# Router chain of a mixture-of-experts layer: raw rows transposed, turned logits, early ranks of tile 0, fp32 gather by feature block

**Profiler page.** One profiled execution on the slowest core, in us unless ns is written; L12 is line 12 of the kernel. 1 busy time (PEld: TensorE's weight loads), 2 busy tenths in 40 slices (PEclk: granted clock), 3 DMA queues, 4 the chain that ended last, 5 costly groups with the idle time before them and its releaser, 6 DMA issues.

```text
span 1107.9 us, 13511 instructions
## 1 busy us (share of the span) xinstructions
PE 1022.7 (92%) x5135; PEld 388.8 (35%) x5135; DVE 284.0 (26%) x620; ACT 107.8 (10%) x217; POOL 30.2 (3%) x28
## 2 busy tenths in 40 slices
PE   7999999999999999999999999999999999999987
PEld 4754445333333332332323333333322333233322
DVE  2241353332222222222122221222222221222213
ACT  2022211100000100000000000000000000000000
POOL 1510100000000000000000000000000000000000
PEclk9999998999999999999999999999999999999999
DMA  9952275999999999999999999999999999999996
GB/s 304 389 234 77 76 319 196 423 421 421 421 421 422 422 422 422 422 422 422 421 422 422 423 422 422 421 422 422 423 422 422 421 422 423 422 422 421 421 423 268
DMA packets 65031, 425.44 MB, mean 384 GB/s; under 512 B 6864, under 2 KB 7888, under 8 KB 15760
## 3 DMA queue, kind: packets, MB, share of 16 engines
q1 hardware_dynamic: 65008, 425.13, 93.4%
HBM read 424.06 MB, written 1.05 MB: 384 GB/s over the span
## 4 chain that ended last, share of the span: by engine, by line
PE 48%; DMA 32%; SPq 17%; issue 1%; DVE 1%; ACT 0%; POOLq 0%; DVEq 0%
DMA ring<-in_w_down 29%; PE bank L1363 19%; SPq L405 10%; PE bank L1386 7%; SPq L414 7%; PE bank L1041 5%; PE bank L1332 3%; PE bank L1065 3%; PE bank L1244 3%; PE bank L1325 2%; DMA ring<-in_w_gate_up 2%; PE bank L1356 1%; PE bank L1376 1%; PE bank L1083 1%; PE bank L1337 1%
## 5 line engine op out<-in xcount | busy, mean ns | idle before, releaser
L1363 PE MATMUL bank<-ring,area 128*64 128x512 f32 x2048 | 458.8, 596 | 13.0 <-DMA ring<-in_w_gate_up 13.0
L1386 PE MATMUL bank<-ring,area 128*64 128x512 f32 x1024 | 242.3, 601 | 51.3 <-DMA ring<-in_w_down 51.3
L1363 PEld LDWEIGHTS bank<-ring,area 128*64 128x64 f32 x2048 | 136.6, 136 | 294.3 <-issue 222.8
L952 DVE TENSOR_TENSOR h<-h,bank 128x512 f32<-128x512 f32 x128 | 81.9, 681 | 261.9 <-PE bank L1332 261.9
L1386 PEld LDWEIGHTS bank<-ring,area 128*64 128x64 f32 x1024 | 66.4, 136 | 223.7 <-issue 116.7
L938 DVE TENSOR_SCALAR area<-bank 128x512 f32<-128x512 f32 x32 | 22.1, 691 | 218.8 <-PE bank L1363 218.8
L906 DVE TENSOR_TENSOR area<-bank,table 128x512 f32<-128x512 f32 x32 | 22.1, 691 | 218.0 <-PE bank L1325 218.0
L1332 PE MATMUL bank<-area 64*128 64x512 f32 x256 | 72.0, 640 | 0.8 <-ACT area L634 0.8
L1041 PE MATMUL bank<-ring,xT 128*128 128x512 f32 (+1 forms) x128 | 56.1, 574 | 7.3 <-DMA ring<-in_w_in 6.7
L1325 PEld LDWEIGHTS bank<-area 128*128 128x128 bf16 x792 | 45.4, 99 | 27.5 <-issue 26.0
L1325 PE MATMUL bank<-area 128*128 128x128 bf16 x792 | 51.2, 222 | 1.4 <-DVE area L891 1.4
(11 more groups left out here) (166 smaller groups left out, 387.2 us busy)
## 6 DMA issues: line engine op xcount, KB each, us to landing
ring<-in_w_gate_up SPq DMA_DIRECT2D x256, 1024.0 KB, 26.6
ring<-in_w_down SPq DMA_DIRECT2D x127, 1024.0 KB, 26.5
ring<-in_w_in SPq DMA_DIRECT2D x10, 1024.0 KB, 15.8
ring<-in_w_out SPq DMA_DIRECT2D x4, 1024.0 KB, 15.4
ring<-in_mixer_table SPq DMA_DIRECT2D x1, 1136.0 KB, 19.0
xT<-in_xT SPq DMA_DIRECT2D x2, 544.0 KB, 4.9
ring<-in_w_in SPq DMA_DIRECT2D x2, 512.0 KB, 5.9
h<-in_x SPq DMA_DIRECT2D x1, 1024.0 KB, 9.5
```

The lines of the kernel that those rows point to most:

```text
L952: V.tensor_tensor(o, o, bank[b + j][:], ALU.add).then_inc(add_sb, 1)
L1363: ins = T.matmul(bank[f][CAP * j:CAP * (j + 1), :], lhs, src[:, c0:c0 + 512], start=False, stop=(k == KT - 1))
L1386: ins = T.matmul(o[CAP * j:CAP * (j + 1), :], lhs, src[:, i * D + j * 512:i * D + (j + 1) * 512], start=(c == 0 and i == 0), stop=(c == 3 ...
```

**Old kernel.**

- median of 3 runs: 1109.95 us (1109.54 to 1110.4)
- profiled execution: 1109.74 us, span in the trace 1107.9 us
- busy PE, DVE, ACT, POOL: 92%, 26%, 10%, 3% of the span
- HBM read: 424.06 MB, mean 384 GB/s
- chain that ended last: PE 48%, DMA 32%, SyncE's queue 17%

**Computes.**

```python
h = h + mixed @ w_out
xf = _rms_norm(h, norm_ffn_g)                       # (256, 1024)
logits = xf @ router_w + router_b                   # (256, 32)
top_vals, top_idx = lax.top_k(logits, 4)
gate_w = jax.nn.softmax(top_vals, axis=-1)
combine = jnp.einsum('tk,tke->te', gate_w, jax.nn.one_hot(top_idx, 32))
for e in range(32):
    gu = xf @ w_gate_up[e] + b_gate_up[e]           # (.., 2048)
    gate = jnp.minimum(gu[:, :1024], 7.0)
    up = jnp.clip(gu[:, 1024:], -7.0, 7.0)
    y = ((up + 1.0) * gate * jax.nn.sigmoid(1.702 * gate)) @ w_down[e] + b_down[e]
    moe = moe + combine[:, e:e + 1] * y
h = h + moe
```

**Patch.** The rows of `h` are transposed as they are, without waiting for their norm, and the feature gain is multiplied into the router's weights once, early. The logits are computed turned (experts on partitions, tokens along the row), in four groups of partitions that take two feature tiles each; they are copied to SBUF, and one matmul against a 0/1 matrix turns them back and sums the groups. The norm of a row is applied to its logits together with the bias. ScalarE writes the scaled rows `xr`, and only the gather reads them. Tile 0 is chosen and ranked before tile 1's last half of `h` is added; the ranks of both tiles have banks of their own. The split in three bf16 parts is gone, and the gather is two fp32 matmuls a feature tile. For expert 0 the gather goes feature tile by feature tile (`gather_one`, `take_one`), two ahead of the first chunk and one more behind each of the chunks after it, instead of four at a time. The first bias product is issued ahead of the ranks, the transposes of the gate matrix between chunks of expert 0, and counts of semaphores follow. The last two matmul pairs use other banks.

The diff, cut to its core (left out are declarations of semaphores, changed counts in the loop over experts, and changed banks at the end):

```diff
--- before.py
+++ after.py
@@ -247,8 +248,8 @@
         xa = gr.rearrange("p a b -> p (a b)")
 
         m = Views(area, 0, 9216)
-        xs = [m.take(P, NT, D, dt=BF16) for _ in range(3)]
-        sel = m.take(P, NT, 2 * CAP, dt=BF16)
+        lt = m.take(P, NT, P)
+        sel = m.take(P, NT, 2 * CAP)
         gsel = m.take(P, NT, P)
         selT = m.take(P, NT, P)
         xg_low = [m.take(P, KT // 2, 2 * CAP) for _ in range(2)]
...
@@ -340,6 +342,7 @@
 
         block = ctx.enter_context(nc.Block())
 
+        LOGIT_BANKS, RANK_BANKS, TOTAL_BANK = (0, 7), (1, 3), 2
         KR_BANKS, QR_BANKS = (0, 1, 7, 4), (2, 3, 0, 4)
         ATT_BANKS = (2, 3, 0, 2)
         MIXT_BANKS, OUT_BANKS, HT_BANKS = (4, 7, 3, 2), (5, 6, 7, 4), (3, 2, 5, 6)
@@ -598,22 +602,17 @@
 
             def squares(t):
                 act.wait_ge(h_ready, t + 1)
+                act.wait_ge(mixT_ps, 2 * NT)
                 S.activation(xr[:, t, :], h[:, t, :], ACT.Square, accum_out=sso[:, t:t + 1]).then_inc(sq_done, 1)
 
-            def high_part(t):
-                act.wait_ge(xf_ready, t + 1)
-                S.copy(xs[0][:, t, :], xr[:, t, :]).then_inc(high_sb, 1)
-
-            def middle_part(t):
-                act.wait_ge(low_ready, 2 * t + 1)
-                S.copy(xs[1][:, t, :], xr[:, t, :]).then_inc(high_sb, 1)
+            def normalise(t):
+                act.wait_ge(rstd_ready, POWERS - 1 + t)
+                S.activation(xr[:, t, :], h[:, t, :], ACT.Copy, scale=sso[:, t:t + 1]).then_inc(xf_ready, 1)
 
             squares(0)
-            high_part(0)
+            normalise(0)
             squares(1)
-            middle_part(0)
-            high_part(1)
-            middle_part(1)
+            normalise(1)
             for t in range(NT):
                 act.wait_ge(nmax_ready, t + 1)
                 S.activation(eexp[:, t, :], lx[:, t, 0:E], ACT.Exp, bias=nmax[:, t:t + 1]).then_inc(e_exp, 1)
@@ -697,6 +696,9 @@
             dve.wait_ge(ld_tab, 16)
             rstd_wait()
             V.tensor_tensor(ssx2[:], ssx[:], ssx[:], ALU.mult).then_inc(rstd2_ready, 1)
+            V.tensor_tensor(wr, wr, spread_cols(g_ffn, KT, E), ALU.mult).then_inc(wr_ready, 1)
+            for j in range(3):
+                link(V.memset(limits[:, j:j + 1], CAP * (j + 1) + 0.5))
 
@@ -829,71 +831,86 @@
                 return V.tensor_tensor(h[:, t, j * 512:(j + 1) * 512], h[:, t, j * 512:(j + 1) * 512],
                                        bank[OUT_BANKS[2 * t + j]][:], ALU.add)
 
-            def normalise_h(t):
+            def variance_h(t):
                 dve.wait_ge(sq_done, 2 + t)
                 variance(sso[:, t:t + 1], D)
-                rstd_wait()
-                V.tensor_scalar(xr[:, t, :], h[:, t, :], sso[:, t:t + 1], None, ALU.mult).then_inc(xf_ready, 1)
 
             def take_hT(t):
 
                 for q in range(2):
                     dve.wait_ge(xfT_ps, 2 * t + q + 1)
-                    V.tensor_tensor(xT[:, 4 * q:4 * q + 4, t * P:(t + 1) * P], four(bank[HT_BANKS[2 * t + q]][:]),
-                                    spread_cols(g_ffn[:, 4 * q:4 * q + 4], 4, P), ALU.mult).then_inc(xfT_sb, 1)
-
-            def rest(t):
-
-                dve.wait_ge(high_sb, 2 * t + 1)
-                V.tensor_tensor(xr[:, t, :], xr[:, t, :], xs[0][:, t, :], ALU.subtract).then_inc(low_ready, 1)
-
-            def low_part(t):
-                dve.wait_ge(high_sb, 2 * t + 2)
-                V.tensor_tensor(xs[2][:, t, :], xr[:, t, :], xs[1][:, t, :], ALU.subtract).then_inc(low_ready, 1)
+                    V.tensor_copy(xT[:, 4 * q:4 * q + 4, t * P:(t + 1) * P], four(bank[HT_BANKS[2 * t + q]][:])).then_inc(xfT_sb, 1)
+
+            def take_logits(t):
+
+                dve.wait_ge(logit_ps, 2 * t + 1)
+                V.tensor_copy(lt[:, t, :], bank[LOGIT_BANKS[t]][:, 0:P]).then_inc(lt_sb, 1)
 
             def choose(t):
 
-                dve.wait_ge(logit_ps, t + 1)
-                link(V.tensor_tensor(lx[:, t, 0:E], bank[(0, 7)[t]][:, 0:E], tab("br"), ALU.add))
+                dve.wait_ge(logit_ps, 2 * t + 2)
+                link(V.scalar_tensor_tensor(lx[:, t, 0:E], bank[LOGIT_BANKS[t]][:, 2 * P:2 * P + E], sso[:, t:t + 1], tab("br"),
+                                            ALU.mult, ALU.add))
                 link(V.max(top8[:], lx[:, t, 0:E]))
                 link(V.tensor_copy(rep8[:, 0:4], top8[:, 0:4]))
-                V.tensor_scalar(nmax[:, t:t + 1], top8[:, 0:1], -1.0, None, ALU.mult).then_inc(nmax_ready, 1)
                 link(V.match_replace(lrep[:, t, :], rep8[:], lx[:, t, :], BIG))
                 V.tensor_scalar(mask[:, t, :], lrep[:, t, 0:E], BIG, None, ALU.is_equal).then_inc(mask_ready, 1)
+                V.tensor_scalar(nmax[:, t:t + 1], top8[:, 0:1], -1.0, None, ALU.mult).then_inc(nmax_ready, 1)
+
+            def take_rank(t):
+
+                dve.wait_ge(mask_ready, t + 1)
+                dve.wait_ge(rank_ps, t + 1)
+                link(V.scalar_tensor_tensor(rank[:, t, 0:E], bank[RANK_BANKS[t]][:, 0:E], 1.0, mask[:, t, :], ALU.add, ALU.mult))
+
+            def sel_tile(e, t):
+
+                for c in range(2):
+                    ins = V.tensor_scalar(sel[:, t, c * CAP:(c + 1) * CAP], iota1[:, 0:CAP], rank[:, t, bass.ds(e + c, 1)],
+                                          None, ALU.is_equal)
+                return ins
+
+            def make_pick(e):
+                V.tensor_copy(pick, expert[0:96, bass.ds(e, 1)].broadcast_to([96, CAP])).then_inc(pick_ready, 1)
+
+            def xg_part(c, k):
+
+                return (xg_low[c] if k < 4 else xg_high)[:, k % 4, :]
+
+            def take_one(k, b, n):
+
+                dve.wait_ge(head_ps, n)
+                V.tensor_scalar(xg_part(0, k), bank[b][:, 0:P], g_ffn[:, k:k + 1], None, ALU.mult).then_inc(head_sb, 1)
 
             dve.wait_ge(out_ps, 1)
             link(add_mix(0, 0))
             add_mix(0, 1).then_inc(h_ready, 1)
-            normalise_h(0)
+            take_hT(0)
+            variance_h(0)
+            make_pick(0)
+            V.memset(over[:, 2:3], 0.0).then_inc(gu_read, 1)
             dve.wait_ge(out_ps, 2)
             link(add_mix(1, 0))
-            take_hT(0)
+            take_logits(0)
+            rstd_wait()
+            choose(0)
             dve.wait_ge(chunk_used, PRE)
             add_mix(1, 1).then_inc(h_ready, 1)
-            rest(0)
-            normalise_h(1)
-            low_part(0)
+            take_rank(0)
+            sel_tile(0, 0)
             take_hT(1)
-            choose(0)
-            rest(1)
+            variance_h(1)
+            take_logits(1)
+            rstd_wait()
             choose(1)
-            low_part(1)
-
-            dve.wait_ge(mask_ready, NT)
-            dve.wait_ge(rank_ps, 1)
-            for t in range(NT):
-                link(V.scalar_tensor_tensor(rank[:, t, 0:E], bank[1][:, t * E:(t + 1) * E], 1.0, mask[:, t, :], ALU.add, ALU.mult))
+            take_rank(1)
+            sel_tile(0, 1).then_inc(sel_ready, 1)
 
             def make_sel(e):
 
-                for c in range(2):
-                    for t in range(NT):
-                        ins = V.tensor_scalar(sel[:, t, c * CAP:(c + 1) * CAP], iota1[:, 0:CAP], rank[:, t, bass.ds(e + c, 1)],
-                                              None, ALU.is_equal)
+                for t in range(NT):
+                    ins = sel_tile(e, t)
                 ins.then_inc(sel_ready, 1)
@@ -905,13 +922,13 @@
             def take_xg(dst, h0):
                 V.tensor_tensor(dst, four(bank[4][:]), spread_cols(g_ffn[:, h0:h0 + 4], 4, 2 * CAP), ALU.mult).then_inc(xg_sb, 1)
 
-            make_sel(0)
-            make_pick(0)
-            link(V.tensor_reduce(over[:, 3:4], bank[1][:, 2 * E:3 * E], X, ALU.max))
-            for j in range(3):
-                link(V.tensor_scalar(over[:, j:j + 1], over[:, 3:4], CAP * (j + 1) + 0.5, None, ALU.is_gt))
+            dve.wait_ge(rank_ps, 3)
+            link(V.tensor_reduce(over[:, 3:4], bank[TOTAL_BANK][:, 0:E], X, ALU.max))
+            link(V.tensor_scalar(over[:, 0:3], limits[:], over[:, 3:4], None, ALU.is_lt))
             link(V.tensor_reduce(over[:, 4:5], over[:, 0:3], X, ALU.add))
             V.tensor_scalar(rounds_i[:], over[0:1, 4:5], 1.0, None, ALU.add).then_inc(rounds_ready, 1)
+            take_one(0, 4, 1)
+            take_one(1, 7, 2)
 
             dve.wait_ge(e_exp, NT)
@@ -975,21 +994,19 @@
                     make_sel(e + 3)
 
             with dve.Fori(0, rounds) as r:
-                dve.wait_ge(xg_ps, r * E + 1)
-                take_xg(xg_low[0], 0)
-                dve.wait_ge(xg_ps, r * E + 2)
-                take_xg(xg_high, 4)
+                for k in range(2, KT):
+                    take_one(k, (4, 7)[k % 2], r * KT + (k + 1))
                 make_sel(2)
                 activate(r * E, r * ROUND_CH + base, r * PER_ROUND + (PRE + HEAD))
@@ -1246,17 +1263,25 @@
 
             def transpose_h(t):
 
```

(200 more changed lines are left out.)

6 lines of the change are left out of this document (2 added, 4 removed).

**Forecast.** The prediction took the end to stand a fixed distance behind the weight stream's restart, set by expert 0's first chunk. That chunk 5.5 us earlier, against 0.5 us for bubbles, gave 1105.0 us, range 1102.6 to 1107.4.

**Effect.** About level: a run takes 0.25% less time than it did.

| | before | changed |
|---|---|---|
| median | 1110.40 us (1109.33 to 1111.62) | 1107.69 us (1106.55 to 1108.72) |
| ratio to the kernel before, 95% interval | 1 | 0.9975 (0.9968 to 0.9983) |
| span of the profiled execution | 1107.9 us | 1105.2 us |

The change makes the kernel 2.7 us faster, where 5.4 us had been forecast (from the 1110.4 us of these runs to 1105.0; 4.95 us from the 1109.95 us measured earlier). The time lies 0.3 us outside the stated range.

What follows compares the result with a forecast made beforehand.

Steps and rivals of the forecast that it cites:

- The DMA engines are full from 400 us on, PE's work there is hidden, and the tail behind the last load stays: Later experts: DMA full at 422 GB/s, longer fp32 gathers, under half a microsecond each, hidden under the stream; tail unchanged.
- The chain up to the first chunk gets 5.5 us shorter: Router path to expert 0's first gate-up chunk: that chunk would end near 174.3 us against 179.86, 5.5 us earlier.
- The end stands a fixed distance behind the moment of the restart: Weight stream, stopped at 168 to 170 us: the change is worth what it brings expert 0's first chunk forward, 5.5 us.
- 0.5 us for bubbles, as a gather stands between chunks: Expert 0's gate-up chunks: a block gather now between them costs 0.5 us, set against the 5.5 us gain.
- The way to a slower end: First expert: fp32 gathers and DVE's six small evictions at half clock free slots later, giving 1113 us; chance of slower 0.05.

**Why half of the forecast gain did not arrive.**

The main cause: the change brings the first gate-up chunk of expert 0 5.5 us forward, but it puts six gathers of a feature tile between the chunks, so that from the second chunk on ring slots come free every 2.51 us instead of every 1.72, and the chunk whose slot the DMA engines come to wait for, expert 1's first, starts only 2.1 us earlier (194.83 against 196.94 us). The stream keeps no stock of free slots, and loses from 192 to 204 us 2.7 us of the 5.4 that it had won. With these gathers left out (and the gather ahead of expert 1 cut, and its bias selection made early) the kernel took 1104.61 us, 5.6 below the one before, and the stretch from 198 to 204 us ran at 416 GB/s instead of 273. Of the missing 2.7 us the gathers between the chunks alone account for 2.1: with the other two edits kept and these gathers in place the kernel took 1106.72 us.

Step by step:

- *The DMA engines are full from 400 us on, PE's work there is hidden, and the tail behind the last load stays.* Right. The stream ran at 422 GB/s from 400 to 1090 us before and after. The fp32 gathers took 2.05 us instead of 1.51 an expert, 0.54 more, where under half a microsecond had been put, and with 22 of them cut to an eighth, which took 27 us off PE, the kernel still took 1107.96 us. From the last three down chunks' start to the end of the span it was 12.9 us before (1094.97 to 1107.9) and after (1092.34 to 1105.2).
- *The chain up to the first chunk gets 5.5 us shorter.* Right, nearly to the tenth, with luck in its last link: turning of tile 1's raw rows at 164.03 (forecast 164.3), mask at 168.6 (168.8), selection at 169.8 (170.0), first chunk from 171.96 (171.8) to 174.4 (174.3). The last link had been put as one gather of 0.9 us and its scaling, 1.8 us together. In fact PE ran both early gathers ahead of the chunk, 2.05 us from 169.98 to about 172.0, and the first tile's scaling (0.35 us, done at 171.56) ran beside the second; the two sums happen to agree. The clock was low there as assumed: PE stood still until 169.98 but for two short products, the granted clock of the next two us was 0.50, and the first chunk took 2.46 us instead of 1.94.
- *The end stands a fixed distance behind the moment of the restart.* Wrong as a rule. With two gathers moved ahead of the first chunk the restart came 2.1 us later than in the changed kernel, and the kernel took 1107.99 us, only 0.3 more. What fits the runs better is the largest of all releases, each less the time of one transfer (1 MB / 422 GB/s = 2.49 us) for every chunk in the queue ahead of it. Before, the loads into the first, second and ninth slot were issued at 179.9, 183.2 and 198.9 us; less 0, 2.5 and 19.9 us that is 179.9, 180.7 and 179.0. So even there the second release, behind a gather of four feature tiles, weighed a little more than the first, and the rule held roughly because from then on slots came free every 1.72 us. After the change the first weighs 174.5 and the ninth 196.8 - 19.9 = 176.9. The difference between the largest is 3.8 us, where 2.7 were measured: the reckoning names the slot that holds the stream, and 1.1 us of its size stay open. With no gathers between the chunks the first release, 174.7, was the largest (the ninth weighed 191.0 - 19.9 = 171.1), 6.0 us below the 180.7 of the kernel before, where 5.6 were measured.
- *0.5 us for bubbles, as a gather stands between chunks.* This is the term that failed: it was named, but put at 0.5 us, less than the 0.79 us that a single gather adds, and not summed over six. Six gathers add 0.79 us each to the 1.72 us of a chunk, 4.7 us by the eighth chunk, and the transposes of the gate matrix 0.2, against one gather that added 1.6 us between chunks before: 3.3 us, which is what is gone of the first chunk's 5.4 us by expert 1's. By the gain that did not arrive the term was worth 2.7 us instead of 0.5, and leaving out the gathers alone gave back 2.1.
- *The way to a slower end* (gathers and small evictions that starve the first expert at half clock) named the right place, but not its size: VectorE's evictions of 0.35 us never kept PE waiting, and in the profiled execution the clock was back at full before the second chunk.

The forecast could have found it: in the timeline before, the seven chunks at 1.72 us and the 5.3 us from the end of expert 0's last chunk (193.4) to the end of expert 1's first (198.7) were there to be added up. That pause, gather, spread, bias product and one chunk, releases nothing. It was bridged before by the stock that the faster chunks had built up, and not after. It does not shrink by cutting PE's work alone: with the gather in it down from 2.05 to 0.49 us, PE waited 1.47 us for VectorE, which selects the bias row only behind the activation, and the kernel took 1107.26 us.

The Trainium skill, in "DMA: Bandwidth & Descriptors", section "Anatomy of one DMA — SWDGE (gpsimd) path", gives a DMA's time as a fixed part of about 2 us, mostly the confirmation that the last byte landed, and bytes / 436e3 us, fitted on DMAs that GpSimd issued. For 1 MB the second part would be an estimated 2.4 us. The trace's full stream, issued by SyncE, shows 2.49 us a chunk, so that hardly any of the fixed part is paid when chunks follow one another; no run here measures that part by itself.

**What to carry to other kernels.**

When a stream of loads is fed by slots that a consumer frees, list the times at which each of the next ten or so slots comes free, take off one transfer time for each one ahead, and look for the largest; the first release alone sets the end only while all later ones come faster than the transfers. Work that is moved from ahead of the first release to between the releases is not gone: it is paid again at the first pause in which nothing is released. And before cutting an engine's work in such a pause, look at what the other engine does beside it, as the wait for it may be next to the one that is cut.

**What the runs showed of the hardware.**

A DMA share of 1.0 was not always the full rate. From 183 to 192 us the changed kernel shows a share of 1.02 and 375 GB/s, where the kernel without gathers between the chunks shows 1.01 and 426. In the changed kernel the slots came free one at a time, every 2.51 us or a little more, at about the pace of the transfers (2.49 us). Why the engines count as busy while fewer bytes move was not tested; the bytes are the column to read.

The clock's way back up differs between executions. Up to the first gate-up chunk the kernels after the change, but for the one with reordered gathers, are the same program, and that chunk took 2.46, 2.95, 2.68, 2.85 and 3.68 us in the profiled executions of five of them (1.94 at full clock); in the sixth, without gathers between the chunks, it was about 2.6, the 9.48 us of five chunks less four at 1.72. In the slowest the granted clock was 0.50 from 172 to 174 us and 0.61 from 174 to 177, in the fastest 0.74 and 1.00. So 1.2 us of the restart, the difference between 2.46 and 3.68, goes with that. The Trainium skill, in "TensorE: Matmul & The Clock Gate", section "What's actually happening", says that the clock has two levels and that the cold stretch of one and the same kernel varies from run to run; the trace agrees, with the five durations above.
